# Hybrid decoder trunk: the recurrence heads' steps start one projection unit later

### What does this kernel compute?

```python
rq, rk, rv, rg, gq, gf, gi, gg = jnp.split(h @ w_in, splits, axis=-1)
...
logf = jnp.log(lbh + (1.0 - lbh) * jax.nn.sigmoid(gf_))
kk = (1.0 - lbh) * jax.nn.sigmoid(-gf_)
qq = jax.nn.silu(gq.astype(f32)).reshape(B, T, G_HEADS, G_EXP)
...
def step(S, inp):                      # hgrn2_scan, per chunk
    qc, kc, gc, vc = inp
    bcum = jnp.cumsum(gc, axis=1)
    inter = jnp.einsum('blhe,bhev->blhv', qc * jnp.exp(bcum), S)
    rel = bcum[:, :, None] - bcum[:, None, :]
    rel = jnp.where(mask[None, :, :, None, None], rel, -jnp.inf)
    scores = jnp.einsum('btshe,bshe->bhts', qc[:, :, None] * jnp.exp(rel), kc)
    intra = jnp.einsum('bhts,bshv->bthv', scores, vc)
    btot = bcum[:, -1]
    S_new = jnp.exp(btot)[..., None] * S + jnp.einsum('bshe,bshv->bhev', kc * jnp.exp(btot[:, None] - bcum), vc)
    return S_new, inter + intra
```

### What was edited?

HB is the first unit behind which a head's step is done. It goes from 9 to 10, so each step of each of the four heads is done one unit later in the loops of TensorE, VectorE and ScalarE, and GpSimd's work, which waits for theirs, follows. All that is bound to a unit number of its own stays where it was. The wait of TensorE at odd units from HB on for the eviction of the unit before is dropped at unit 9.

```diff
-        HB = 9
+        HB = 10
```

### Where does the old version spend its time?

The page is one execution under the profiler, slowest core; times in us unless marked ns, Lnnn a source line. Parts: engine busy times, 40 slices in busy tenths (PEclk is TensorE's granted clock), DMA queues, the critical chain, the costliest instruction groups (busy, mean ns, idle before and its releaser), DMA issues.

```text
span 2485.5 us, 44462 instructions
## 1 busy us (share of the span) xinstructions
PE 2414.9 (97%) x18881; PEld 2297.4 (92%) x18881; DVE 1342.2 (54%) x1772; ACT 797.4 (32%) x1105; POOL 355.4 (14%) x494
## 2 busy tenths in 40 slices
PE   6999999999989999999999999999999989999999
PEld 6999999999879999999999999989655689999998
DVE  4343434578575444334334445843688866666654
ACT  3222223444433222223222222334444433222222
POOL 1000000123001123000000000000222102444432
PEclk9999999999989999999999999999999999999999
DMA  3333333332214555332333332322444446888974
GB/s 107 89 93 93 96 89 124 99 85 76 71 38 131 162 160 131 100 86 85 93 88 89 110 87 77 91 79 65 153 153 148 145 145 203 290 300 294 297 243 166
DMA packets 444570, 325.19 MB, mean 131 GB/s; under 512 B 14713, under 2 KB 391845, under 8 KB 444301
## 3 DMA queue, kind: packets, MB, share of 16 engines
q1 hardware_dynamic: 427512, 274.90, 37.3%
q0 software_dynamic: 13232, 42.10, 4.7%
q10 hardware_dynamic: 3728, 6.87, 0.8%
HBM read 278.95 MB, written 44.99 MB: 130 GB/s over the span
## 4 chain that ended last, share of the span: by engine, by line
PE 86%; DVE 8%; DMA 2%; ACT 2%; issue 2%; SPq 0%; POOL 0%; DVEq 0%; ACTq 0%; POOLq 0%
PE ps L1955 74%; PE ps L2438 3%; DMA m_c_ring<-in_state_mlstm_C 2%; PE ps L2224 2%; DVE m_qcs L1719 1%; PE ps L2058 1%; PE ps L2366 1%; PE ps L2412 0%; DVE m_acc L1719 0%; PE ps L2019 0%; PE ps L2353 0%; PE ps L2117 0%; ACT m_w_hi L704 0%; DVE m_rstd L1219 0%; DVE m_w_lo L1204 0%
## 5 line engine op out<-in xcount | busy, mean ns | idle before, releaser
L1955 PE MATMUL ps<-m_n_hi,m_w_hi 128*128 128x260 f32 x3808 | 772.4, 284 | 9.0 <-DVE m_w_lo L1204 9.0
L1955 PE MATMUL ps<-m_n_hi,m_w_lo 128*128 128x260 f32 x3808 | 769.0, 284 | 0.0
L1955 PE MATMUL ps<-m_n_lo,m_w_hi 128*128 128x260 f32 x3808 | 767.9, 283 | 0.0
L1204 DVE TENSOR_TENSOR m_w_lo<-m_w_raw,m_w_hi 128x1024 fp32r<-128x1024 f32 (+1 forms) x312 | 409.0, 1311 | 361.2 <-ACT m_w_hi L704 356.0
L1955 PEld LDWEIGHTS ps<-m_n_hi,m_w_hi 128*128 128x128 f32 x3808 | 589.8, 189 | 11.6 <-DVE m_w_lo L1204 5.9
L1955 PEld LDWEIGHTS ps<-m_n_hi,m_w_lo 128*128 128x128 f32 x3808 | 588.9, 189 | 0.0
L1955 PEld LDWEIGHTS ps<-m_n_lo,m_w_hi 128*128 128x128 f32 x3808 | 587.7, 189 | 0.0
L704 ACT ACTIVATE m_w_hi<-m_w_raw 128x1024 fp32r<-128x1024 f32 (+1 forms) x312 | 347.6, 1114 | 232.8 <-PE ps L1955 226.8
L1955 PE MATMUL ps<-m_h_hi,m_w_hi 128*128 128x260 f32 x1408 | 283.9, 283 | 0.0
L1955 PE MATMUL ps<-m_h_hi,m_w_lo 128*128 128x260 f32 x1408 | 283.0, 282 | 0.0
L1955 PE MATMUL ps<-m_h_lo,m_w_hi 128*128 128x260 f32 x1408 | 282.5, 282 | 0.0
(11 more groups left out here) (432 smaller groups left out, 2542.1 us busy)
## 6 DMA issues: line engine op xcount, KB each, us to landing
m_w_raw<-in_ffn_w_gate SPq DMA_DIRECT2D x88, 512.0 KB, 4.0
m_w_raw<-in_ffn_w_up SPq DMA_DIRECT2D x88, 512.0 KB, 3.9
m_w_raw<-in_ffn_w_down SPq DMA_DIRECT2D x64, 704.0 KB, 4.6
m_c_ring<-in_state_mlstm_C SPq DMA_DIRECT2D x128, 256.0 KB, 3.6
m_u_ring<-in_state_mlstm_C SPq DMA_DIRECT2D x128, 256.0 KB, 5.9
out_C_s<-m_u_ring POOLq DMA_DIRECT2D x128, 256.0 KB, 5.6
m_w_raw<-in_ev_w_in SPq DMA_DIRECT2D x32, 512.0 KB, 4.1
m_w_raw<-in_ml_w_in SPq DMA_DIRECT2D x32, 512.0 KB, 4.1
```

Of the source, the lines that this page charges most:

```text
L1204: v.tensor_tensor(w_lo[:, j % 2, 0:kt * P], w_raw[:, j % 2, 0:kt * P], w_hi[:, j % 2, 0:kt * P].bitcast(F32), ALU.subtract).then_inc(S("w_ ...
L1955: last = mm(out[:, t, :], w[:, j % 2, c], r[:, k0 + k, t * HT:(t + 1) * HT], start=start and k == 0 and n == 0, stop=stop and k == kt - 1 ...
```

### What were the times without the change?

| what | value |
|---|---|
| median of three runs | 2486.98 us |
| profiled execution | 2487.29 us, span 2485.5 us |
| TensorE matmul busy | 2414.9 us, 97% of the span |
| VectorE busy | 1342.2 us, 54% |
| ScalarE busy | 797.4 us, 32% |
| GpSimd busy | 355.4 us, 14% |
| chain that ended last | PE 86%, DVE 8%, DMA 2%, ACT 2%, issue 2% |

### What was expected?

TensorE was taken to set the pace through the first mixer's 32 projection units. About 3.5 us gained at the front, with small shifted collisions, net about 3 us: 2486.98 - 3 = 2484.0 us, between 2480.8 and 2487.4.

### Did it help?

New time over old: 0.9974, so close to no change.

The changed kernel takes 2480.36 us (2476.37 to 2481.9, 11 runs) beside 2486.23 us (2483.9 to 2488.77, 11 runs) before: ratio 0.9974, 95% interval 0.9966 to 0.9981, so 4.7 to 8.5 us faster. Both hold a gain of about 5 us.

A forecast was written before the change was run, and what follows sets the result against it.

The forecast's parts named there:

- the sum's term for head 3's start: Unit 24: rotary work that made head 3's start late leaves, against sample queries that sit there; about 0.6 us gained.
- Head 0's start: Behind unit 10 instead of 9, logarithms are over before the weight split; 0.8 us idle left, front gains about 3.5 us.
- The 1.7 us of lowered clock: After head 0's 3.0 us wait the clock averaged 0.80 over 8.4 us, counted as 1.7 us of that wait's cost.
- Rotary work taken on before head 2's start: Unit 19, where a head's norm reciprocal now falls, takes rotary work on; 0.4 us lost.
- The reciprocal ahead of the sample sum: In unit 29 the reciprocal stands before the sample sum that TensorE waits for; 0.3 to 0.6 us lost.
- The tail after the units: After unit 31: same matmuls and VectorE work in the same order.
- The way to a slower kernel: VectorE's queue late at units 20 and 29: 2 x 4.7 us against 3.9 gained, about 2492.5 us; slower by over 0.2%: 0.07.

The follow-up runs named there:

- second series: The changed kernel, unchanged, run again with a second profile, against the kernel before: 2482.7 us beside 2487.01 us, ratio 0.9981 (0.9972 to 0.9990).
- second pair: Second profiles of the kernel before and of the changed kernel, both unchanged; spans 2483.7 and 2476.2 us.

### Why was the prediction right in direction and too small?

The prediction was 2484.0 us, 3 us faster, between 2480.8 and 2487.4; measured were 2480.36 us and, in a second series, 2482.7 us, with ratios to the kernel before of 0.9974 (0.9966 to 0.9981) and 0.9981 (0.9972 to 0.9990).

The main cause: the change removes idle time of TensorE at the starts of two recurrence heads, whose steps are fitted between the projection's 32 units of 48 matmuls. The waits at the heads' starts sum to 5.5 us before and 2.1 us after. They came from work that stood ahead in the queues of ScalarE and VectorE, and two edits without any shift show it: taking the gate logarithms of heads 1 to 3 later cut the first wait from 3.0 to 1.0 us and gave a ratio of 0.9977 (0.9968 to 0.9987); moving one block of rotary work off VectorE's way to head 3 cut that head's waits from 2.4 to 0.58 us and gave 0.9986 (0.9977 to 0.9996). Both together gave 0.9975 (0.9965 to 0.9985), the same as the shift within the noise.

The step that failed is the sum's term for head 3's start: 0.6 us of gain were put there, with no number for either side of that balance, and it measured 1.62 us. In VectorE's queue ahead of that start 2.1 us of rotary work had stood, and only 0.5 us of sample work took its place.

Point by point:

- Head 0's start, said to gain about 3.5 us since the logarithms on ScalarE no longer hold up the weight split: right on the wait. The idle time fell from 2.97 to 0.82 us (about 0.8 was forecast). The end of unit 10 and the transposes came 3.73 us earlier in the first pair of profiles, but 2.2 us in the second pair, so it is in part luck that the first pair gave the 3.5 us.
- The 1.7 us of lowered clock counted into that wait: the step that tied them to it was wrong. In a second profile of the kernel before, the clock behind the same 3.0 us wait was 1.00, not 0.80, and about as much time was lost instead at unit 28, where the sample states and the unit took 12.42 us instead of 10.89. The sum held, and no run shows why: the stretch from unit 9's end to the retention scores took 194.2 and 194.0 us before, 189.2 and 189.1 us after.
- Head 3's start, said to gain 0.6 us since rotary work leaves it and sample queries stand there instead: mis-sized, and the main miss of the sum. From the end of the unit's matmuls to the end of head 3's transposes it took 5.24 us before and 3.62 us after, a gain of 1.62 us. The rotary work left VectorE's way as forecast; it had taken 599.99 - 597.91 = 2.1 us, and the sample work takes 600.41 - 599.93 = 0.5 us. VectorE's rows ahead of head 3's decayed keys, in the kernel before:

```profile
593.85 3.35 DVE L1446 RECIPROCAL m_sqb<-m_sqb 128x512 f32<-128x512 f32 x1
...
597.91 0.69 DVE L1370 SCALAR_TENSOR_TENSOR m_rq<-m_rq,m_tab 128x520 f32<-128x520 f32 x1
598.63 0.70 DVE L1371 SCALAR_TENSOR_TENSOR m_tmp<-m_tmp,m_tab 128x520 f32<-128x520 f32 x1
599.37 0.70 DVE L1372 TENSOR_TENSOR m_rq<-m_rq,m_tmp 128x520 f32<-128x520 f32 x1
599.99 1.22 DVE L1204 TENSOR_TENSOR m_w_lo<-m_w_raw,m_w_hi 128x1024 fp32r<-128x1024 f32 x1
```

  and in the changed one:

```profile
595.89 3.34 DVE L1446 RECIPROCAL m_sqb<-m_sqb 128x512 f32<-128x512 f32 x1
...
599.93 0.38 DVE L1484 TENSOR_SCALAR m_qs<-m_rq 128x8 f32<-128x8 f32 x4
...
600.41 1.22 DVE L1204 TENSOR_TENSOR m_w_lo<-m_w_raw,m_w_hi 128x1024 fp32r<-128x1024 f32 x1
```

  From the reciprocal's start to the weights' low part, which heads the queue of head 3, it is 599.99 - 593.85 = 6.14 us before and 600.41 - 595.89 = 4.52 us after, the same 1.62 us less.
- Rotary work taken on before head 2's start, said to lose 0.4 us: 0.08 us (2.80 to 2.88 us from the unit's end to the end of the transposes).
- The reciprocal ahead of the sample sum that TensorE waits for, said to lose 0.3 to 0.6 us: about 0.36 us, most of it the product that sums the squares, 0.41 us there against 0.14 before.
- The tail after the units, said to be unchanged: right; its waits of 4.4 and 0.7 us are the same, and the one ahead of the output products was 2.1 and 2.9 us in the two profiles before, 2.7 and 2.6 us in the two after.
- The way to a slower kernel, a full wait at each of two later collisions: neither came up. The prediction set 3.9 us of gain against them, where its own terms give 3.5 + 0.6 = 4.1 us.

So in the first pair of profiles the terms sum to 3.73 + 1.62 - 0.08 - 0.36 = 4.9 us where 3 were forecast, and behind the stretch's 5.0 us nothing is given back: the output products of the mixer start 5.2 us earlier (717.09 and 711.92 us). In the second pair head 0's term is 1.5 us smaller, and unit 28 gives 12.42 - 10.87 = 1.55 us in its place. The medians of the changed kernel moved by 2.3 us between the two series, one just below the range and one inside it.

What stays open is how much of the 5 us is clock. In the two pairs of profiles 3.4 us is idle time, and most of the rest a clock that is lowered once less (a step of about 1.5 us). But the edit that only moved rotary work kept the 3.0 us wait and, in its profile, lost nothing to the clock there nor at unit 28 (stretch 188.8 us), and another, with heads 1 to 3 shifted and the same wait, lost more (195.3 us). The removed idle time alone is shown; that fewer lowered stretches follow from it is not.

### What carries over to other kernels?

Where several engines walk one schedule, look at what stands in each queue ahead of the operand that TensorE waits for: here three logarithms that nobody needed yet, and rotary work behind a reciprocal, cost 3.7 us of idle time (5.5 us of waits at the heads' starts, 1.8 us with both moved) while TensorE was 97% busy. Reordering just those gave the whole gain of shifting the schedule, within the noise. A gain of some microseconds that a pair of profiles puts down to a clock level should be read from second profiles of both kernels before it is given a cause.

### What did the runs show of the hardware?

The granted clock moved between executions of the same program. After a wait of 3.0 us that was the same in four profiles of three kernels, the mean over the next 8.4 us was 0.80 in two of them and 1.00 in two. In the first profile of the kernel before, where the wait ends at 475.00 us, it was 0.50 from 477.0 to 478.3 us and 1.00 from 478.7 to 479.9 us, TensorE's two levels of 1.2 and 2.4 GHz; pairs of matmuls began 0.43 us apart in the one and 0.24 us apart in the other. The work of the sample states (32 matmuls of one column) with the unit behind them took 9.30 us in two of the eight profiles, 10.85 to 10.89 in four and 12.41 or 12.42 in two, in steps of about 1.5 us. The page "TensorE: Matmul & The Clock Gate" of the Trainium skill, Part 1, says that the monitor behind this clock is free-running and is not reset when a kernel starts, so that the same kernel warms up differently from run to run. These profiles agree, in mid-kernel, with 0.80 and 1.00 behind the same wait.

Loading another function table on ScalarE took 1.28 us (ahead of the logarithms), and the first logarithm began 0.02 us after the load ended. The page "ScalarE: Activation LUTs" of the Trainium skill, section "What ACT_TABLE_LOAD costs", gives about 1283 ns for the load and a drain of about 1380 ns besides. The load agrees; the drain does not show here, where the whole switch took 1.3 us from the end of the instruction before it, and the measured 1.3 us is what counts in this kernel.
